# Expert weights in whole matrices: two-megabyte loads for gate, up and down

## The chip, the cores and the metric

The kernel runs on one core of a Trainium2 chip. TensorE (PE in the profile) multiplies matrices, ScalarE (ACT) and VectorE (DVE) do the elementwise work, and SyncE (SP) issues nearly all DMA loads, which sixteen DMA engines carry from HBM into SBUF. The metric is the device time of one execution in microseconds. Three runs of the kernel before gave 1538.45, 1539.95 and 1541.85 us; the median is 1539.95 us.

## The reference

The kernel computes three transformer layers on 256 tokens of width 1024, in fp32. The third ends in a mixture of 32 experts, two per token, and that is the part in question:

```python
def expert_block(args):
    xb, e = args
    return (jax.nn.silu(xb @ w1[e]) * (xb @ w3[e])) @ w2[e]
ys = lax.map(expert_block, (xs, block_e)).reshape(n_rows, d)
ys = ys * row_w[:, None].astype(h.dtype)
return jnp.zeros((t, d), h.dtype).at[row_tok].add(ys)
```

`w1` (gate) and `w3` (up) of an expert are 1024 x 512 floats, `w2` (down) is 512 x 1024: 2 MB each, 6 MB an expert and 192 MB in all (MB is 1,048,576 bytes here). Every expert's weights are read, and each is used once.

## The kernel before

Everything is written for the engines by hand, each engine with its own program, with semaphores between them. The experts come last. Their weights go through slots of SBUF, 1 MB each (128 partitions x 8 KB): ten slots of the ring that earlier layers used (`R`, 0 to 9) and nine more (10 to 18) in room that becomes free. An expert takes six loads (`LOADS`), numbered `j` = 0 to 5: the first half of the gate matrix, the first half of up, the second half of gate, the second half of up, and the two halves of down. `order` lists them expert after expert; for the last two experts both gate/up pairs come ahead of both down pairs. Expert `b` is counted from 0, so that the ninth is expert 8.

How a matrix is laid out matters. Gate and up are viewed as `(p k) n -> p k n` with k = 8: partition p holds rows 8p to 8p+7, which lie 16 KB in one piece in HBM. A half takes four of the eight rows, so that each partition's piece is 8 KB long and every other 8 KB is skipped. Down is cut in its rows: each half is 256 rows, two to a partition, and again 8 KB a partition.

`more_load` (L2756) makes one such load. SP issues the loads strictly in the order of the list (L3552 to L3569). Ahead of a load it waits until the earlier occupant of the slot has been used: `load.after.used` is a count of the semaphore `X0.used`, which PE raises four times in an expert's gate and up step and twice in its down step (L3179, L3229). In the steady state the loads take the 18 slots of `turn` in rotation, so that a load waits for the load 18 places ahead of it.

PE's program for an expert is: gate and up (`pe_gate_up`, L3164), the return of the expert before to token order (`pe_back`), two transposes (`pe_turned`), now and then a gather of tokens, and down (`pe_down`, L3216). `landed` (L3154) makes PE wait for a load and returns the view from which the multiplying instructions read. In `pe_gate_up` PE waits for the first halves of gate and up, multiplies, waits for the second halves, multiplies. Each is 16 calls that show as 32 matrix instructions, four in different column strips at a time, with 32 tokens as the stationary operand and 256 weight columns as the moving one. `ACT` then copies out the sums, PE transposes, ACT and DVE form the hidden values `HT`, and PE multiplies them with down.

After expert 29 each engine comes to a branch (`where_crowded`, L3385), which reads a count and goes on with `pe_last`: gate and up of expert 30, then of 31, then their down steps, the return to token order and the last norm.

Of the kernel before, what the change touches and what calls it, by code (L numbers as in the profile page):

```python
# [4 lines left out]
F32 = mybir.dt.float32  # L5
# [13 lines left out]
N_EXP = 32  # L19
# [91 lines left out]
SLOTS = 10  # L111
# [43 lines left out]
def fm(ap, k):  # L155
    return ap.rearrange("p (k n) -> p k n", k=k)

def block_program(nc, A):
    def sem(name):  # L160
        return nc.alloc_semaphore(name)

    def at(name, shape, dt, off):
        return nc.alloc_sbuf_tensor_at(name, shape, dt, offset=BASE + off)
# [9 lines left out]
    def slot_at(k):  # L174
        return oR + 8 * KB * k if k < 8 else oW + 22 * KB + 8 * KB * (k - 8)
# [113 lines left out]
    d_ring = [sem(f"d_ring{k}") for k in range(SLOTS)]  # L289
# [40 lines left out]
    ring = Ring(SLOTS)  # L330
# [5 lines left out]
    def column_load(src, c0, n):  # L336
        v = src.rearrange("(k p) n -> p k n", p=128)
        return ring.plan(lambda e, k: e.dma_start(fm(R[k][:, 0:8 * n], 8), v[:, :, c0:c0 + n]).then_inc(d_ring[k], 16))
# [10 lines left out]
    def out_load(src, c0):  # L349
        lo, hi = pair_rows(src)  # L350
        rest = src[512:1024].rearrange("(k p) n -> p k n", p=128)

        def fill(e, k):
            dst = fm(R[k][:, :], 8)
            e.dma_start(dst[0:64, 0:4, :], lo[:, :, c0:c0 + 256]).then_inc(d_ring[k], 16)
            e.dma_start(dst[64:128, 0:4, :], hi[:, :, c0:c0 + 256]).then_inc(d_ring[k], 16)
            e.dma_start(dst[:, 4:8, :], rest[:, :, c0:c0 + 256]).then_inc(d_ring[k], 16)
        return ring.plan(fill, parts=3)
# [76 lines left out]
    for i in range(2):  # L435
# [18 lines left out]
        for c in range(4):  # L454
            load = out_load(A["w_out"][i], 256 * c)
# [4 lines left out]
        for half in range(2):  # L460
            first_of["gu", i, half] = len(tiles)
            for c in range(0, 1408, 256):
                n = min(256, 1408 - c)
# [8 lines left out]
                x = c // 256  # L472
# [25 lines left out]
    for j, (name, m) in enumerate(pieces):  # L498
        if name == "g":
            load = column_load(A["w_in_2"][0], 3584, 8)  # L500
            tiles.append(Tile([(load, 0, 8)], 36, 256))
        else:
            if m % 2 == 0:
                halves[name] = column_load(A["w_in_2"][0], column_of[name] + 128 * m, 256)
            load = halves[name]
# [22 lines left out]
    for i in range(2):  # L528
        for half in range(2):
            for m in range(11):  # L530
                g = 11 * (2 * i + half) + m
# [18 lines left out]
    for t, tile in enumerate(tiles):  # L550
        j = t - first_of["in2"]
# [421 lines left out]
    room, x, users = {}, 0, [0, 0, 0]  # L973
    first_third, t2 = first_of["in2"] + 5, first_of["out2"]
    fours[t2] = OUT2_ROOMS
    for t in range(N_TILES):
# [7 lines left out]
        else:  # L984
            x = 2 if t == first_third else x % (3 if first_third < t < t2 else 2)
# [1712 lines left out]
    def small(*shape):  # L2698
        n = int(np.prod(shape))
        ap = RT[:, used_columns[0]:used_columns[0] + n]  # L2700
        used_columns[0] += n
        if len(shape) == 2:
            ap = ap.rearrange("p (a b) -> p a b", a=shape[0])
        elif len(shape) == 3:
            ap = ap.rearrange("p (a b c) -> p a b c", a=shape[0], b=shape[1])
        return ap
# [4 lines left out]
    R1, RD, WGT, IDF = small(2), small(2), small(2, 2), small(2, 2)  # L2711
# [7 lines left out]
    w_src = (A["w1_2"][0], A["w3_2"][0], A["w2_2"][0])  # L2719
# [10 lines left out]
    LOADS = 6  # L2730

    def expert_view(b, j):

        src = w_src[(0, 1, 0, 1, 2, 2)[j]]
        if j < 4:
            return src[b].rearrange("(p k) n -> p k n", k=8)[:, 4 * (j // 2):4 * (j // 2) + 4, :], 4
        return src[b][256 * (j - 4):256 * (j - 4) + 256].rearrange("(p k) n -> p k n", k=2), 2

    X0 = Experts("e", 0, N_EXP, [])

    MORE = ((o2 + 8320, (s_mld, 24)), *((oS + 7840 + 8 * KB * q, (s_mm, t2 + 2)) for q in range(3)), (oH + 8 * KB, (s_mm, t2 + 5)),
            (oG, (s_mm, N_TILES)), (oX, (s_rtp, 1)), (oX + 8 * KB, (s_rtp, 1)), (oZ + 8 * KB, (s_r5, 3)))
    ONCE = 4
    d_more = [sem(f"d_more{q}") for q in range(len(MORE))]
    R += [at(f"R{SLOTS + q}", [128, 2048], F32, off) for q, (off, _) in enumerate(MORE)]
    latest = {}
    for q in range(len(MORE)):
        latest[SLOTS + q] = Load(SLOTS + q, 0, None)
# [3 lines left out]
    order = [(b, j) for b in range(N_EXP - 2) for j in range(LOADS)]  # L2753
    order += [(N_EXP - 2 + x, j) for js in (range(4), range(4, 6)) for x in range(2) for j in js]

    def more_load(l, k):  # L2756

        src, kn = expert_view(*order[l])
        landed_at = d_ring[k] if k < SLOTS else d_more[k - SLOTS]
        load = Load(k, latest[k].landed + 16, lambda e, k: e.dma_start(fm(R[k][:, :], kn), src).then_inc(landed_at, 16))  # L2760
        load.after, latest[k] = latest[k], load
        load.used = (X0.used, l + 1)
        ring.loads.append(load)
        X0.rooms.append((k, landed_at, load.landed))

    d_halves = sem("d_halves")
    HALVES = [at(f"RH{x}", [128, 2, 512], F32, off) for x, off in enumerate((oG + 10 * KB, oZ + 16 * KB))]

    d_parts = sem("d_parts")  # L2770
# [3 lines left out]
    def parts_load(l):  # L2774

        src, kn = expert_view(*order[l])
        read_by = Load(SLOTS + len(MORE) + 1, 0, None)
        read_by.used = (s_mlp, 4)

        def fill(e, k):  # L2780
            for x, pieces_of_row in enumerate(PARTS):
                n = 512 // len(pieces_of_row)
                for y, piece in enumerate(pieces_of_row):
                    e.dma_start(piece, src[:, x, n * y:n * y + n]).then_inc(d_parts, 16)

        load = Load(SLOTS + len(MORE) + 1, 16 * sum(len(p) for p in PARTS), fill)
        load.after, load.used = read_by, (X0.used, l + 1)
        ring.loads.append(load)
        X0.rooms.append((None, d_parts, load.landed))

    def part(k, g):
        row = PARTS[k]
# [2 lines left out]
    def halves_load(l):  # L2795

        b, j = order[l]
        src, kn = expert_view(b, j)
        read_by = Load(SLOTS + len(MORE), 0, None)
        read_by.used = (s_rtp, 2)  # L2800

        def fill(e, k):
            for x in range(2):
                e.dma_start(HALVES[x][:, :, :], src[:, 2 * x:2 * x + 2, :]).then_inc(d_halves, 16)

        load = Load(SLOTS + len(MORE), 32, fill)
        load.after, load.used = read_by, (X0.used, l + 1)
        ring.loads.append(load)
        X0.rooms.append((None, d_halves, 32))
        return l  # L2810

    for k in range(SLOTS):
# [2 lines left out]
    places = by_split[:4] + [third.slot, by_split[4], SLOTS, by_split[5]] + list(range(SLOTS + 1, SLOTS + ONCE)) + [fourth.slot]  # L2815
    places += by_split[6:] + list(range(SLOTS + ONCE, SLOTS + len(MORE)))
    parts_load(0)
    for l, k in enumerate(places):
        more_load(l + 1, k)
    in_halves = halves_load(len(places) + 1)  # L2820
    turn = [k for k in places if k != SLOTS + ONCE]
    for l in range(in_halves + 1, LOADS * N_EXP):
        more_load(l, turn[(l - in_halves - 1) % len(turn)])
    gain_follows = ring.loads[-LOADS * (N_EXP - 8)]
    X1 = Experts("x", N_EXP, N_EXTRA, [(l % SLOTS, d_ring[l % SLOTS], latest[l % SLOTS].landed + 16 * (l // SLOTS + 1))
                                       for l in range(LOADS * N_EXTRA)])

# [322 lines left out]
    def step_of(X, b, j):  # L3150

        return order.index((b, j)) if X is X0 else LOADS * b + j

    def landed(e, X, b, j):  # L3154
        slot, count, value = X.rooms[step_of(X, b, j)]
        e.wait_ge(count, value)
        if count is d_parts:
            return part
        if slot is None:
            return lambda k, g: HALVES[k // 2][:, k % 2, 256 * g:256 * g + 256]  # L3160
        w = fm(R[slot][:, :], 4 if j < 4 else 2)
        return lambda k, g: w[:, k, 256 * g:256 * g + 256]

    def pe_gate_up(e, X, b):  # L3164

        first = X is X0 and b == 0
        e.wait_ge(X.xg, 1 if first else 2 if X is X0 and b < 2 else less(X, 8 * (b // BATCH) + 8))
        if b:
            e.wait_ge(X.u, b)
        x = XG[b // BATCH % 2][:, :, CAP * (b % BATCH):CAP * (b % BATCH) + CAP]  # L3170
        for hf in range(2):
            if first and hf:
                e.wait_ge(X.xg, 2)
            w = [landed(e, X, b, 2 * hf), landed(e, X, b, 2 * hf + 1)]
            for k in range(4):
                for g in range(4):
                    mm = e.matmul(PS[4][32 * g:32 * g + 32, 0:256], x[:, 4 * hf + k, :], w[g // 2](k, g % 2),  # L3177
                                  start=(hf == 0 and k == 0), stop=(hf == 1 and k == 3))
                    if k == 3 and g % 2:  # L3179
                        mm.then_inc(X.used, 1)  # L3180
# [431 lines left out]
```

## Time and profile before

| what | value |
|---|---|
| median of three runs | 1539.95 us |
| profiled execution | 1540.99 us |
| its span, first to last instruction | 1538.6 us |
| PE busy over the span | 89% |
| mean granted clock of TensorE | 0.951 |
| DMA traffic | 392.39 MB (decimal), 160,651 packets |
| expert loads of 1 MB on SP's queue (two more in halves or parts) | 190 |

The span is cut into 40 slices of 38.5 us on the profile's page. PE's row there shows nine tenths or more up to the 31st slice or so and six or seven after it, while the DMA row shows nines from the 29th slice on.
### The profile page before, as it was taken

The numbers are of one execution on the slowest core, as the hardware profiler recorded it, in microseconds if no ns is written. First come the engines' busy times: TensorE is split into PE (matmuls) and PEld (weight loads), VectorE is DVE, ScalarE is ACT, GpSimd is POOL, SyncE is SP. The second block draws the span as 40 slices with busy tenths as digits, with TensorE's granted clock in tenths as the row PEclk, the third lists the DMA queues.
The fourth block names the chain that finished last, engine by engine and source line by source line (L and its number), as shares of the span: only waits on it lengthen the run. The fifth ranks groups of instructions, "written<-read, shape, count | busy, mean of one in ns | idle before, by whom it ended". The sixth has DMA issues, their size and how long they took to land.

```text
span 1538.6 us, 24557 instructions
## 1 busy us (share of the span) xinstructions
PE 1371.2 (89%) x10275; PEld 1037.6 (67%) x10275; DVE 699.4 (45%) x1272; ACT 512.1 (33%) x947; POOL 66.2 (4%) x74
## 2 busy tenths in 40 slices
PE   6999999999999999999999999999996677776664
PEld 3765668887878787757999998899753333333332
DVE  4336546675545444675655667677521101010111
ACT  4426433222122223654543445555411101100001
POOL 1040010000000001111000000000000000000000
PEclk9999999999999999999999999999999878778788
DMA  8990326545754343616666449356999999999996
GB/s 339 411 304 1 147 73 241 192 148 189 291 174 158 120 158 108 208 40 250 213 196 201 131 167 309 97 164 239 415 425 426 425 427 424 427 425 426 426 426 259
DMA packets 160651, 392.39 MB, mean 255 GB/s; under 512 B 11653, under 2 KB 125081, under 8 KB 127002
## 3 DMA queue, kind: packets, MB, share of 16 engines
q1 hardware_dynamic: 159962, 389.34, 66.6%
q8 instruction: 83, 1.36, 0.3%
q10 hardware_dynamic: 576, 1.44, 0.3%
q14 instruction: 30, 0.25, 0.0%
HBM read 389.71 MB, written 1.05 MB: 254 GB/s over the span
## 4 chain that ended last, share of the span: by engine, by line
PE 65%; DMA 24%; DVE 4%; ACT 4%; issue 2%; SPq 0%; DVEq 0%; ACTq 0%
DMA R<-in_w_dram 22%; PE ps L1072 15%; PE ps L1073 15%; PE ps L1080 15%; PE ps L3177 3%; PE ps L1123 2%; PE ps L671 2%; PE ps L1117 2%; PE ps L1118 2%; DMA R<-in_w_ada_dram 2%; PE ps L1573 1%; PE ps L1550 1%; PE ps L1518 1%; PE ps L1637 1%; PE ps L3227 1%
## 5 line engine op out<-in xcount | busy, mean ns | idle before, releaser
L1040 DVE TENSOR_TENSOR WL<-R,WH 128x1024 fp32r<-128x1024 f32 (+1 forms) x201 | 225.2, 1137 | 163.9 <-ACT WH L1030 163.9
L1072 PE MATMUL ps<-HH,WH 128*128 128x256 f32 (+2 forms) x872 | 273.1, 335 | 0.0
L3177 PE MATMUL ps<-R,XG 128*32 128x256 f32 x2016 | 169.5, 492 | 113.3 <-DMA R<-in_w_dram 107.7
L1073 PE MATMUL ps<-HL,WH 128*128 128x256 f32 (+2 forms) x872 | 269.5, 329 | 0.0
L1030 ACT ACTIVATE WH<-R 128x1024 fp32r<-128x1024 f32 (+1 forms) x201 | 189.9, 961 | 139.2 <-PE ps L1080 105.5
L3177 PEld LDWEIGHTS ps<-R,XG 128*32 128x32 f32 x2016 | 84.6, 136 | 190.2 <-issue 173.3
L1072 PEld LDWEIGHTS ps<-HH,WH 128*128 128x128 f32 (+1 forms) x872 | 164.0, 188 | 25.5 <-issue 8.6
L1073 PEld LDWEIGHTS ps<-HL,WH 128*128 128x128 f32 (+1 forms) x872 | 164.6, 189 | 16.5
L1080 PE MATMUL ps<-HH,WL 128*128 128x256 f32 (+2 forms) x872 | 164.9, 331 | 0.0
L1072 PE MATMUL ps<-GH,WH 128*128 128x512 f32 (+1 forms) x480 | 154.2, 340 | 1.4 <-ACT WH L1030 1.4
L1073 PE MATMUL ps<-GL,WH 128*128 128x512 f32 (+1 forms) x480 | 153.4, 339 | 0.0
L1080 PEld LDWEIGHTS ps<-HH,WL 128*128 128x128 f32 (+1 forms) x872 | 133.6, 187 | 17.8 <-issue 1.1
L3214 DVE TENSOR_TENSOR HT<-ps,SIL 128x128 f32<-128x128 f32 x32 | 9.3, 292 | 288.2 <-ACT SIL L3208 288.2
L3186 ACT ACTIVATE U<-ps 128x256 f32<-128x256 f32 x32 | 19.8, 619 | 322.2 <-PE ps L3177 322.2
L1072 PEld LDWEIGHTS ps<-GH,WH 128*128 128x128 f32 x480 | 90.3, 188 | 14.2 <-issue 3.5
L1073 PEld LDWEIGHTS ps<-GL,WH 128*128 128x128 f32 x480 | 90.2, 188 | 10.8
L1080 PE MATMUL ps<-GH,WL 128*128 128x512 f32 (+1 forms) x480 | 93.3, 340 | 0.0
L1080 PEld LDWEIGHTS ps<-GH,WL 128*128 128x128 f32 x480 | 75.6, 188 | 11.0
L1177 DVE SCALAR_TENSOR_TENSOR XT<-ps,MOD,XT 128x256 f32<-128x256 f32 x80 | 36.4, 481 | 92.3 <-PE ps L1080 92.3
L1855 ACT ACTIVATE GH<-TMP 128x512 fp32r<-128x512 f32 (+1 forms) x44 | 23.1, 525 | 138.7 <-DVE TMP L1865 138.7
L3227 PE MATMUL ps<-R,HT 128*32 128x256 f32 x1024 | 62.3, 382 | 4.5 <-DVE HT L3214 2.8
L693 DVE SCALAR_TENSOR_TENSOR R<-R,SC,R 128x2048 f32<-128x2048 f32 x28 | 65.1, 2346 | 0.0
(518 smaller groups left out, 1731.7 us busy)
## 6 DMA issues: line engine op xcount, KB each, us to landing
R<-in_w_dram SPq DMA_DIRECT2D x190, 1024.0 KB, 26.5
R<-in_w_ada_dram SPq DMA_DIRECT2D x72, 1024.0 KB, 7.9
R<-in_w_gate_up_dram SPq DMA_DIRECT2D x40, 1024.0 KB, 6.7
R<-in_w_in_dram SPq DMA_DIRECT2D x20, 1024.0 KB, 8.2
R<-in_w_down_dram SPq DMA_DIRECT2D x16, 768.0 KB, 4.3
R<-in_w_down_dram SPq DMA_DIRECT2D x16, 640.0 KB, 4.2
R<-in_w_in_dram SPq DMA_DIRECT2D x8, 512.0 KB, 7.3
R<-in_w_out_dram SPq DMA_DIRECT2D x16, 256.0 KB, 8.3
```

The costliest lines, as they stand in the source:

```text
L671: last = e.matmul(PS[6][32 * g:32 * g + 32, :], SC[:, k, :], R[load.slot][:, 512 * g:512 * g + 512], start=(k == 0), stop=(k == 7))
L693: e.scalar_tensor_tensor(sums[x][:, :], R[load.slot][:, :], SC[:, k, v:v + 1], sums[x][:, :], ALU.mult, ALU.add)\
L1030: last = e.activation(H, w, ACT.Copy)
L1040: last = e.tensor_tensor(L, w, H.bitcast(F32), ALU.subtract)
L1072: e.matmul(b[0:n, 0:N], H[:, k, 0:n], xh(k, N), start=(begins and k == ks[0]), stop=False)
L1073: e.matmul(b[0:n, 0:N], H[:, k, 0:n], xl(k, N), start=False, stop=False)
L1080: last = e.matmul(b[0:n, 0:N], L[:, k, 0:n], xh(k, N), start=False, stop=(k == K - 1))
L1117: e.matmul(b[:, 0:N], room[t0 + j][0][:, k, :], xh(k, N), start=(k == 0), stop=False)
L1118: e.matmul(b[:, 0:N], room[t0 + j][0][:, k, :], xl(k, N), start=False, stop=False)
L1177: e.scalar_tensor_tensor(XT[:, j, sl], bank_of(t)[:, sl], MOD[:, i, gate + j, col:col + 1], XT[:, j, sl], ALU.mult, ALU.add).then_inc(s_xr, 1)
L3177: mm = e.matmul(PS[4][32 * g:32 * g + 32, 0:256], x[:, 4 * hf + k, :], w[g // 2](k, g % 2), start=(hf == 0 and k == 0), stop=(hf == 1 and ...
L3227: mm = e.matmul(PS[6][32 * g:32 * g + 32, 0:256], HT[b % 2][:, 2 * hf + k, :], w(k, g), start=(hf == 0 and k == 0), stop=(hf == 1 and k == 1))
```

## The change

From expert 8 on, gate and up are loaded as whole matrices: one load of 2 MB, 16 KB a partition, in one piece of HBM for each partition. For experts 11 to 29 (`ALL_WIDE`) down is loaded whole as well, with k = 4: partition p holds rows 4p to 4p+3. Where down is whole, hidden value 4p + 2h + i has to come where 256h + 2p + i came before, and so `landed` hands out the gate and up columns in pairs, with a step of four columns: `(p x i) -> x p i` with x = 2 and i = 2.

A whole matrix takes a pair of neighbouring slots. There are seven pairs (`PAIRS`), starting at slots 12, 16, 0, 4, 2, 6 and 8, and whole loads take them in rotation. Down of experts 8, 9, 10, 30 and 31 stays in halves, each in a slot of its own (`SINGLE`). A whole load waits for whichever of the pair's two last occupants is used later. All else stays: the number and the order of the instructions of PE, ACT, DVE and POOL differ only in which tiles they read.

```diff
-    for l in range(in_halves + 1, LOADS * N_EXP):
+    for l in range(in_halves + 1, LOADS * WIDE_FROM):
         more_load(l, turn[(l - in_halves - 1) % len(turn)])
-    gain_follows = ring.loads[-LOADS * (N_EXP - 8)]
+    gain_follows = ring.loads[-1]
+    PAIRS = (12, 16, 0, 4, 2, 6, 8)
+    WIDE_FROM, ALL_WIDE = 8, range(11, N_EXP - 2)
+    SINGLE = {8: (11, 15), 9: (18, 10), 10: (9, 8), N_EXP - 2: (11, 15), N_EXP - 1: (18, 10)}
+    for l in range(LOADS * WIDE_FROM, LOADS * N_EXP):
+        b, j = order[l]
+        if j < 2:
+            wide_load(l + 2, b, j)
+        elif j == 4 and b in ALL_WIDE:
+            wide_load(l + 1, b, 2)
+        elif j >= 4 and b not in ALL_WIDE:
+            more_load(l, SINGLE[b][j - 4])
+    def wide_load(l, b, j):
+        k = PAIRS[len(wide) % len(PAIRS)]
+        src = w_src[j][b].rearrange("(p k) n -> p k n", k=4 if j == 2 else 8)
...
+        load.after = max((latest[k], latest[k + 1]), key=lambda x: x.used[1])
+        load.used = (X0.used, l + 1)
...
     def landed(e, X, b, j):
+        matrix, half, kn = (j % 2, j // 2, 4) if j < 4 else (2, j - 4, 2)
+        if X is X0 and (b, matrix) in wide:
+            slot, count, value = wide[b, matrix]
+            e.wait_ge(count, value)
+            w = fm(DOUBLE[slot][:, :], 2 * kn)
+            if matrix < 2 and (b, 2) in wide:
+                return lambda k, g: w[:, kn * half + k, :].rearrange("q (p x i) -> q x p i", x=2, i=2)[:, g, :, :]
+            return lambda k, g: w[:, kn * half + k, 256 * g:256 * g + 256]
```

On SP's queue 636 rows become 569, which is 67 fewer. The first place to look at is the step from expert 10 to expert 11. In the kernel before the queue there holds the six loads of expert 10 (slots 6, 2, 7, 10, 8, 11; the tile `R_54` is slot 0, `R_63` slot 9, `R_230` slot 10 and `R_238` slot 18) and then the first two of expert 11:

```order
L2760 DMA R_60<-in_w_2_dram 128x2048
L2760 DMA R_56<-in_w_2_dram 128x2048
L2760 DMA R_61<-in_w_2_dram 128x2048
L2760 DMA R_230<-in_w_2_dram 128x2048
L2760 DMA R_62<-in_w_2_dram 128x2048
L2760 DMA R_231<-in_w_2_dram 128x2048
L2760 DMA R_232<-in_w_2_dram 128x2048
L2760 DMA R_233<-in_w_2_dram 128x2048
```

The occupants for which expert 11's first two loads (`R_232`, `R_233`) wait are 18 loads back: the first halves of gate and up of expert 8.

In the changed kernel the same stretch is gate and up of expert 10 on the pairs 2 and 6 (`RD_243`, `RD_244`), its down halves on slots 9 and 8 (`R_63`, `R_62`), and then gate of expert 11 on the pair of slots 8 and 9 (`RD_245`) and its up on the pair 12 (`RD_239`):

```order
L2775 DMA RD_243<-in_w_2_dram 128x4096
L2775 DMA RD_244<-in_w_2_dram 128x4096
L2764 DMA R_63<-in_w_2_dram 128x2048
L2764 DMA R_62<-in_w_2_dram 128x2048
L2775 DMA RD_245<-in_w_2_dram 128x4096
L2775 DMA RD_239<-in_w_2_dram 128x4096
```

`RD_245` lies on the same slots as the two loads just ahead of it in the queue, and so it waits for the use of these two: the end of expert 10's down step.

The second place is PE's program there. In the kernel before, after the transposes and a gather, come down of expert 10 from two slots and gate and up of expert 11, first halves (`R_232`, `R_233`) and then second halves (`R_57`, `R_63`), each pair of rows four times over:

```order
L3194 MATMUL ps<-RES,U_186 128x128 x2
L3089 MATMUL ps<-SLOT_181,H2T 128x256 x2
L3227 MATMUL ps<-R_62,HT_189 32x256 x8
L3227 MATMUL ps<-R_231,HT_189 32x256 x8
L3177 MATMUL ps<-R_232,XG_180 32x256 x2
L3177 MATMUL ps<-R_233,XG_180 32x256 x2
...
L3177 MATMUL ps<-R_57,XG_180 32x256 x2
L3177 MATMUL ps<-R_63,XG_180 32x256 x2
```

In the changed kernel the same instructions read from one whole gate and one whole up matrix, this pair of rows eight times over, and down of expert 11 comes from one whole matrix (`RD_240`):

```order
L3230 MATMUL ps<-RES,U_186 128x128 x2
L3117 MATMUL ps<-SLOT_181,H2T 128x256 x2
L3263 MATMUL ps<-R_63,HT_189 32x256 x8
L3263 MATMUL ps<-R_62,HT_189 32x256 x8
L3213 MATMUL ps<-RD_245,XG_180 32x256 x2
L3213 MATMUL ps<-RD_239,XG_180 32x256 x2
...
L3263 MATMUL ps<-RD_240,HT_190 32x256 x16
```

The sequence of PE is the same; what moved is that the waits for second halves fall together with those for first halves, at the head of an expert's gate and up step.

## Rows read from the trace of the kernel before

**Rows 1.** The page's 40 slices: DMA busy in tenths, and GB/s.
```profile
DMA  8990326545754343616666449356999999999996
GB/s 339 411 304 1 147 73 241 192 148 189 291 174 158 120 158 108 208 40 250 213 196 201 131 167 309 97 164 239 415 425 426 425 427 424 427 425 426 426 426 259
```
**Rows 2.** Stretches: busy us per engine; clock, DMA share and GB/s end the row.
```profile
1150.00:1200.00 50.00, 35.60 (x500) 20.27 (x488) 8.73 (x23) 5.93 (x13) 0.00 (x0) 0.93 1.01 425
1300.00:1350.00 50.00, 34.76 (x408) 18.44 (x404) 6.09 (x16) 5.80 (x12) 0.00 (x0) 0.83 1.01 425
1450.00:1500.00 50.00, 31.14 (x392) 15.85 (x384) 5.55 (x15) 4.21 (x10) 0.00 (x0) 0.90 1.01 426
```
**Rows 3.** PE's waits from 1180 to 1500 us: total us, times, longest.
```profile
PE ps L3177 <- DMA R<-in_w_dram: 97.4, 42, 4.2
```
**Rows 4.** PE's timeline at expert 10: start us, us, instruction, idle before it.
```profile
1202.18 3.64 PE L3177 MATMUL ps<-R,XG 128*32 128x256 f32 x32 [3.99 <-DMA R<-in_w_dram]
1207.09 3.64 PE L3177 MATMUL ps<-R,XG 128*32 128x256 f32 x32 [1.26 <-DMA R<-in_w_dram]
1210.66 1.15 PE L3256 MATMUL ps<-Y,SBT 32*128 32x256 f32 x16
1212.97 1.93 PE L3227 MATMUL ps<-R,HT 128*32 128x256 f32 x32
1217.77 3.42 PE L3177 MATMUL ps<-R,XG 128*32 128x256 f32 x32 [2.87 <-DMA R<-in_w_dram]
```
**Rows 5.** SP's expert loads: issue in ns; issue to landing in us.
```profile
L2760 SPq DMA_DIRECT2D R<-in_w_dram x190: 327/2104/4512, 1019.7 to 1499.3; - x190
...
DMA to landing us min/median/max: 4.7/26.5/28.1
```
**Rows 6.** SP's waits for PE from 1100 us on: total us, times, longest.
```profile
SPq L2760 <- PE ps L3227: 78.5, 42, 8.1
SPq L2760 <- PE ps L3177: 70.2, 57, 2.2
```
**Rows 7.** The DMA view of single loads issued at 1019.7 and 1040.2 us.
```profile
R<-in_w_dram SPq DMA_DIRECT2D x1, 1024.0 KB, 5.2
...
R<-in_w_dram SPq DMA_DIRECT2D x1, 1024.0 KB, 6.6
```
**Rows 8.** The DMA view from 945 to 972 us, 40 slices: rows of 1 KB.
```profile
GB/s 388 384 387 387 379 350 373 334 352 349 357 387 385 388 381 387 388 388 382 385 385 388 385 388 385 384 164 36 21 0 24 0 0 12 50 202 344 370 382 205
DMA packets 7763, 7.86 MB, mean 291 GB/s; under 512 B 127, under 2 KB 7760, under 8 KB 7760
```
**Rows 9.** A short stretch, columns as in group 2.
```profile
1180.00:1185.00 5.00, 3.60 (x50) 1.89 (x42) 1.52 (x4) 0.97 (x3) 0.00 (x0) 1.00 1.02 433
```
**Rows 10.** PE's timeline at experts 6 and 7, and at the end.
```profile
1151.16 3.63 PE L3177 MATMUL ps<-R,XG 128*32 128x256 f32 x64
...
1162.66 1.93 PE L3177 MATMUL ps<-R,XG 128*32 128x256 f32 x32 [1.97 <-DMA R<-in_w_dram]
...
1166.84 1.93 PE L3227 MATMUL ps<-R,HT 128*32 128x256 f32 x32
...
1503.75 5.51 PE L3177 MATMUL ps<-R,XG 128*32 128x256 f32 x64 [5.54 <-issue]
...
1515.49 1.93 PE L3177 MATMUL ps<-R,XG 128*32 128x256 f32 x32 [2.92 <-DMA R<-in_w_dram]
...
1521.93 1.15 PE L3256 MATMUL ps<-Y,SBT 32*128 32x256 f32 x16 [0.61 <-DVE Y L3235]
1523.01 1.07 PE L3227 MATMUL ps<-R,HT 128*32 128x256 f32 x16
1525.22 1.07 PE L3227 MATMUL ps<-R,HT 128*32 128x256 f32 x16 [1.14 <-DMA R<-in_w_dram]
```
**Rows 11.** The chain that ended last, before the last load: start us, us.
```profile
1498.26 0.97 SPq L2760
1499.27 25.91 DMA R<-in_w_dram
```

More of the change, by code:

```diff
@@ L2737, in expert_view @@
         return src[b][256 * (j - 4):256 * (j - 4) + 256].rearrange("(p k) n -> p k n", k=2), 2
-    X0 = Experts("e", 0, N_EXP, [])
+    X0 = Experts("e", 0, N_EXP, [None] * (LOADS * N_EXP))
     MORE = ((o2 + 8320, (s_mld, 24)), *((oS + 7840 + 8 * KB * q, (s_mm, t2 + 2)) for q in range(3)), (oH + 8 * KB, (s_mm, t2 + 5)),
@@ L2746, in block_program @@
     R += [at(f"R{SLOTS + q}", [128, 2048], F32, off) for q, (off, _) in enumerate(MORE)]
+    PAIRS = (12, 16, 0, 4, 2, 6, 8)
+    DOUBLE = {k: at(f"RD{k}", [128, 4096], F32, slot_at(k) if k < SLOTS else MORE[k - SLOTS][0]) for k in PAIRS}
+    WIDE_FROM, ALL_WIDE = 8, range(11, N_EXP - 2)
+    SINGLE = {8: (11, 15), 9: (18, 10), 10: (9, 8), N_EXP - 2: (11, 15), N_EXP - 1: (18, 10)}
     latest = {}
@@ L2763, in more_load @@
         ring.loads.append(load)
-        X0.rooms.append((k, landed_at, load.landed))
+        X0.rooms[l] = (k, landed_at, load.landed)
+    def wide_load(l, b, j):
+        k = PAIRS[len(wide) % len(PAIRS)]
+        src = w_src[j][b].rearrange("(p k) n -> p k n", k=4 if j == 2 else 8)
+        landed_at = d_ring[k] if k < SLOTS else d_more[k - SLOTS]
+        load = Load(k, latest[k].landed + 16, lambda e, k: e.dma_start(fm(DOUBLE[k][:, :], 4 if j == 2 else 8), src).then_inc(landed_at, 16))
+        load.after = max((latest[k], latest[k + 1]), key=lambda x: x.used[1])
+        load.used = (X0.used, l + 1)
+        beside = Load(k + 1, latest[k + 1].landed, None)
+        beside.used = load.used
+        latest[k], latest[k + 1] = load, beside
+        ring.loads.append(load)
+        wide[b, j] = (k, landed_at, load.landed)
+    wide = {}
     d_halves = sem("d_halves")
@@ L2788, in parts_load @@
         ring.loads.append(load)
-        X0.rooms.append((None, d_parts, load.landed))
+        X0.rooms[l] = (None, d_parts, load.landed)
     def part(k, g):
@@ L2808, in halves_load @@
         ring.loads.append(load)
-        X0.rooms.append((None, d_halves, 32))
+        X0.rooms[l] = (None, d_halves, 32)
         return l
```

## The prediction

> **What bounds the kernel now.** I read the 40 slices of the page first. From the 29th on (1077 us) the DMA row shows nines and the rate stands at 415 to 427 GB/s until the loads run out [rows 1]. Then the stretches: from 1150 to 1500 us the DMA share is 1.01 at 425 to 426 GB/s, while PE is busy 31 to 36 of 50 us [rows 2]. PE's waits say the same from the other side: 97.4 us of waiting for expert loads from 1180 to 1500 us, in 42 waits [rows 3]. So from about expert 7 on, the time is bytes over rate. At 426 GB/s a load of 1 MB (1,048,576 bytes) takes 2.46 us, a whole matrix 4.92 us and an expert 14.8 us. What counts is whether the change alters the rate, whether it ever leaves the DMA engines without work, and whether PE needs longer after the last landing. A load lands 26.5 us after its issue (median), which is some eleven loads queued ahead [rows 5]; therefore SP's waits for used slots, up to 8.1 us each, cost nothing today [rows 6].
>
> **What the larger loads give.** Counting the diff, 48 gate and up matrices (experts 8 to 31) and 19 down matrices (11 to 29) become whole: 67 loads for 134, which is also the difference of SP's rows, 134 MB in all, or 134 x 2.46 = 330 us of the transfer. Pieces of 16 KB take the place of pieces of 8 KB. What a piece costs apart from its bytes I take from the only stretch with rows of nearly one small size: 1 KB rows go at about 385 GB/s [rows 8], so one of the sixteen engines needs 42.6 ns for a piece of 1,024 bytes; at 426 GB/s it needs 307.7 ns for 8,192 bytes. The straight line through both is 4.7 ns for a piece plus 37.0 ns for 1,024 bytes. Two pieces of 8 KB take 615.4 ns, one of 16 KB then 610.7: 0.8% less, over 330 us **-2.6 us**. Bounds: 0, since no row shows a 16 KB piece of a load and a hidden cost would save nothing; and -5.3 us, if whole matrices went at the fastest short stretch of the trace, 433 GB/s against 426, 1.6% [rows 9]. I take the line.
>
> The Trainium skill (DMA: Bandwidth & Descriptors, section "Where 436 GB/s comes from") puts the ceiling of the SBUF ports at 435.2 GB/s; by it the gain could be 330 x (1 - 426/435.2) = 7.0 us at most. The rows neither reach that rate nor exclude it.
>
> The number of loads is another matter than their pieces. A lone 1 MB load lands 5.2 us after its issue [rows 7], 2.7 us more than its transfer. If that were paid per load, 67 loads fewer would save some 180 us. It isn't: with eleven loads queued and a DMA share of 1.01, the next load's bytes fill that time [rows 2, 5]. The Trainium skill (DMA: Bandwidth & Descriptors, section "Anatomy of one DMA — SWDGE (gpsimd) path") gives a fixed cost of about 2.0 us per DMA, by which the kernel would gain an estimated 134 us; the lone load agrees with such a cost, the queue at 1.01 does not pay it.
>
> **What the larger loads take.** Buffers in rotation go from 18 single slots to seven pairs. In the steady state that is enough. Whole load n waits for load n-7. Gate and up of expert b are used 5.5 us after up lands (64 instructions that begin at the lower clock, [rows 10]); at that moment the next load to be issued still has about four whole loads ahead of it, nearly 20 us of work. Down is used some 4.2 us later, with about five still ahead. Single halves of experts 8 and 9 wait for expert 7's down step at worst, which ends at 1168.8 us [rows 10]; gate and up of expert 8 are queued by then and last until about 1177 us. These waits cost nothing.
>
> One place is different. Gate of expert 11 is put on slots 8 and 9, which hold expert 10's two down halves, the last loads ahead of it in the queue. SP therefore waits there for the end of expert 10's down step, and everything issued before has landed by then: **the DMA engines run dry**. Behind the waiting instruction stand all other loads. Counted from the landing of expert 10's up matrix (1207.1 us, [rows 4]):
> - 5.5 us for its gate and up step, 64 instructions after an idle stretch of about 5 us. The row at 1503.75 us is such a case, 5.51 us after 5.54 us idle; it began at the lower clock [rows 10].
> - 4.2 us from the end of this step to the end of down: 1210.73 to 1214.90 us now [rows 4].
> - 0.3 us for SP to issue (327 ns at least, [rows 5]).
> - 5.2 us until a first megabyte would land in an empty queue [rows 7], and 2.5 us for the second.
>
> That makes 17.7 us until gate of expert 11 has landed. In an unbroken queue it would be down of expert 10 and then this gate, 2 x 4.92 = 9.8 us. The difference is **+7.8 us**. From there the transfer runs unbroken but late. Bounds: if PE were at the full clock throughout (3.63 us for 64 instructions, [rows 10]) and the lone load took 4.7 us [rows 5], it is 5.4 us. If every instruction of the step ran at the lower clock (2 x 3.64, [rows 4]), SP took 1.0 us [rows 11] and the lone load 6.6 us [rows 7], it is 11.7 us. I take 7.8, the case with the idle time nearest to that of expert 10. Nothing covers this: PE waits for the same loads.
>
> **PE's side.** With whole matrices PE starts an expert's gate and up step when up lands, where the second half lands now, and has 64 instructions to do instead of 32. That is 1.9 to 3.6 us later per expert. Per 14.8 us PE needs 5.5 + 4.2 = 9.7 us from up's landing, so it waits for every expert still; cost 0. At the end, up of expert 31 lands where the row at 1515.49 us starts. All 64 instructions at the full clock, as that row has it after 2.92 us of idle time, end at 1519.1 us. The transposes take it to 1520.4; down of 30, a DVE step of 0.6 us and the return take it to 1524.1, and the first half of 31's down to 1525.2 us, just when the last load lands [rows 10]. Cost 0, bound +3.6 us if the step starts and stays at the lower clock. Below nothing it cannot go, since the last down half is still read only after it lands.
>
> For experts 11 to 29 PE reads gate and up columns in pairs, 8 of every 16 bytes. No row shows such a read. If it took twice as long, these steps would take 7.3 us at the full clock and the chain 11.5 of 14.8 us: hidden. Only expert 29 is near the end, and would push expert 30's step by some 2 us. I take 0. The Trainium skill (SBUF — State Buffer, section "Door 1: The DMA port swizzle (why `[64,N]` ≈ `[32,N]`)") says that reads keep full bandwidth if at least two accesses fall in each 16-byte line. Pairs of fp32 values just meet this, so by it the price is 0 as well.
>
> The load of the norm's gain moves one place forward in SP's queue, which costs nothing.
>
> **The sum.** The profiled execution took 1540.99 us, 2.4 us beyond its span of 1538.6. With -2.6 and +7.8 it becomes 1546.2 us. It lay 1.04 us above the median of the runs, so the median goes from 1539.95 to **1545.1 us**.
>
> **Rivals.**
> - *Whole matrices go faster than the line says*, and the gain pays for the gap. The place is the 330 us of whole loads. The two end equal at 426 x 330 / (330 - 7.8) = 436 GB/s with my gap, and at 433 with the smallest gap of 5.4. For it speaks the stretch at 433 [rows 9], and that gate and up are read today with every other 8 KB skipped, whose price no row isolates. Against it: nothing in the trace holds 433 for longer. At 433 GB/s and a gap of 5.4 us the time is 1540.0; with 433 and 7.8 it is 1542.5. For a win beyond the bound of measurement even 436 GB/s (-7.6) with the smallest gap, 1537.8, would not do.
> - *The gap is longer or PE late at the end*: lower clock through expert 10 and a slow restart (11.7 us), no gain from the pieces: 1551.7. With the cold last step as well, 1555.3. For it speaks that expert 10's two halves both ran at the lower clock [rows 4]; against it, that a longer unbroken step came up to speed [rows 10].
> - *Loads cost by number*, against the rows as said: 1539.95 - 180 + 7.8 = about 1368 us.
>
> **Chances.** The measurement of this kernel can tell about 0.2%, 3.1 us, from no change. My case, 1543.1 to 1549 us: 0.60. A longer gap or a late end, 1549 to 1556: 0.13. Whole matrices faster, so that it comes out within 0.2%: 0.20; so fast that it wins by more: 0.06. Loads by number: 0.01. So slower 0.73, the same 0.20, faster 0.07. The range for 8 in 10 reaches from 1541.0, into the rival with the faster rate, to 1552.0.
>
> **What would show it.** In the profile after: one stretch near 1212 to 1219 us in which the DMA engines move nothing, right after expert 10's down halves, with SP waiting for PE's down step (once, for about 5 us), and all later experts shifted by nearly 8 us; a rate of 429 to 430 GB/s in full stretches beyond 1230 us; PE's expert step as one block of 64 instructions of 5 to 6 us; the last down half starting right at its landing. I would be wrong if no such empty stretch showed, if the rate came to 433 or more, or if PE began to work through an expert in more than 14.8 us.

## The result and the profile after

| | before | changed |
|---|---|---|
| median | 1541.30 us (8 runs, 1538.45 to 1543.74) | 1545.97 us (8 runs, 1543.50 to 1548.00) |
| ratio | | 1.0029, 95% interval 1.0020 to 1.0038 |
| profiled execution | 1540.99 us | 1544.14 us |
| its span | 1538.6 us | 1542.2 us |

The changed kernel is slower by 0.29%, or 4.7 us between the medians; 5.2 us were forecast. (The median of before is 1541.30 us over its eight runs; the first three, known at the time of the prediction, had 1539.95.) Medians and ratios here and below are of fast runs; one slow run, of e6_whole_to_the_end (2605.19 us), is left out.

The page's slices of the changed kernel, DMA busy in tenths and GB/s, stand against [rows 1]:

```profile
DMA  8990316545854433716665459257999799999996
GB/s 338 411 298 5 153 66 249 191 140 195 296 176 145 133 144 108 215 32 249 213 215 183 129 184 304 83 173 276 413 425 430 329 430 429 430 428 431 430 429 269
```

Two things are new. Where there was an unbroken row of nines, the 32nd slice now has a 7 and 329 GB/s. And the slices that were at 424 to 427 GB/s are at 428 to 431. The stretches say the same; in each row the DMA share and GB/s come last [rows 2]:

```profile
1200.00:1230.00 30.00, 12.56 (x162) 7.33 (x154) 2.75 (x7) 1.46 (x3) 0.00 (x0) 0.77 0.73 300
1300.00:1350.00 50.00, 34.11 (x406) 19.48 (x410) 4.56 (x12) 4.38 (x9) 0.00 (x0) 0.83 1.01 430
1450.00:1500.00 50.00, 33.90 (x402) 17.48 (x398) 4.56 (x12) 3.89 (x8) 0.00 (x0) 0.81 1.01 431
```

How the hole comes about is read from four views. First the DMA view from 1195 to 1235 us, one number for each microsecond:

```profile
GB/s 442 426 410 410 492 393 410 434 418 385 426 401 262 147 66 0 0 0 0 0 0 229 262 410 426 442 442 426 442 442 393 475 442 377 459 459 393 426 442 410
```

From 1210 to 1216 us nothing moves, with slopes on both sides. Then SP's timeline around it (start us, us, issues):

```profile
1172.99 4.28 SPq L2764 DMA_DIRECT2D R<-in_w_dram  x2
1215.19 23.78 SPq L2775 DMA_DIRECT2D RD<-in_w_dram  x10
```

SP issued expert 10's down halves from 1173 us on and nothing more until 1215.19 us. That it waited for PE's down step is in SP's waits from 1100 us on (total us, times, longest):

```profile
SPq L2775 <- PE ps L3213: 197.0, 20, 15.6
SPq L2775 <- PE ps L3263: 97.5, 19, 37.9
SPq L2764 <- PE ps L3263: 44.8, 11, 17.4
```

The longest wait for the down step, 37.9 us, is this one. In the kernel before SP waited for PE too, 148.7 us in these two groups and never over 8.1 us at a time [rows 6]; what costs time here is not that SP waits but that the queue ended before the wait did. The other waits show the reverse: 197.0 us for gate and up steps, none over 15.6 us, and one of 17.4 us ahead of a single half, with no second hole. The first load after the hole, gate of expert 11, landed 7.8 us after its issue (SP's first issue from the chain that ended last, then the DMA view):

```profile
1215.19 0.33 SPq L2775
RD<-in_w_dram SPq DMA_DIRECT2D x1, 2048.0 KB, 7.8
```

PE's timeline closes the ring, against [rows 4] (the first row, of expert 7, is for later):

```profile
1161.50 3.44 PE L3213 MATMUL ps<-R,XG 128*32 128x256 f32 x32 [2.40 <-DMA R<-in_w_dram]
...
1205.61 5.35 PE L3213 MATMUL ps<-RD,XG 128*32 128x256 f32 x64 [4.50 <-DMA RD<-in_w_dram]
1210.88 1.15 PE L3292 MATMUL ps<-Y,SBT 32*128 32x256 f32 x16
...
1213.19 1.93 PE L3263 MATMUL ps<-R,HT 128*32 128x256 f32 x32
1228.07 6.34 PE L3213 MATMUL ps<-RD,XG 128*32 128x256 f32 x64 [12.95 <-DMA RD<-in_w_dram]
```

Expert 10's down step ends at 1215.12 us, SP issues 0.07 us later, and expert 11 starts at 1228.07 us after 12.95 us of waiting. From one expert's start to the next it is 22.46 us here, where 6 MB take 14.63 us at 430 GB/s: 7.8 us lost.

The end of the kernel is as it was [rows 10]:

```profile
1518.85 3.66 PE L3213 MATMUL ps<-RD,XG 128*32 128x256 f32 x64 [1.91 <-DMA RD<-in_w_dram]
...
1528.52 1.07 PE L3263 MATMUL ps<-R,HT 128*32 128x256 f32 x16 [0.21 <-DMA R<-in_w_dram]
```

Expert 31's 64 instructions run at the full clock (3.66 us, granted clock 1.00), and PE is ready 0.21 us ahead of the last landing. From that landing to the end of the span it is 13.7 us, before it was 13.4.

### The profile page after: what moved, and what is told of

The parts are those of the page before. It is cut to its first block, busy times and chain, and to the rows that moved or that the text cites. A ratio compares the mean times of both kernels' runs of the same rounds, so it can differ in the third digit from the quotient of the medians.

```text
span 1542.2 us, 24490 instructions
## 1 busy us (share of the span) xinstructions
PE 1361.3 (88%) x10275; PEld 1039.1 (67%) x10275; DVE 699.7 (45%) x1272; ACT 511.9 (33%) x947; POOL 65.7 (4%) x74
## 4 chain that ended last, share of the span: by engine, by line
PE 67%; DMA 22%; DVE 4%; ACT 4%; issue 2%; SPq 1%; DVEq 0%; ACTq 0%
DMA RD<-in_w_dram 16%; PE ps L1072 15%; PE ps L1073 15%; PE ps L1080 15%; PE ps L3213 5%; DMA R<-in_w_dram 4%; PE ps L1123 2%; PE ps L671 2%; PE ps L1117 2%; PE ps L1118 2%; DMA R<-in_w_ada_dram 2%; PE ps L1573 1%; PE ps L1550 1%; PE ps L3263 1%; PE ps L1518 1%
## 5 line engine op out<-in xcount | busy, mean ns | idle before, releaser
L3213 PE MATMUL ps<-RD,XG 128*32 128x256 f32 x1536 | 133.4, 519 | 126.6 <-DMA RD<-in_w_dram 120.8
L3213 PEld LDWEIGHTS ps<-RD,XG 128*32 128x32 f32 x1536 | 71.7, 144 | 187.7 <-issue 177.0
L822 POOL TENSOR_TENSOR TMP<-TMP,TMP 128x512 f32<-128x512 f32 (+1 forms) x20 | 27.9, 1394 | 651.2 <-DVE TMP L809 626.4
## 6 DMA issues: line engine op xcount, KB each, us to landing
R<-in_w_dram SPq DMA_DIRECT2D x56, 1024.0 KB, 12.6
```

## The experiments

The theory: the change costs one empty stretch of the DMA engines, because a single wait is uncovered, and gains by larger pieces. Rivals: the time goes to the reads in pairs or to PE's later start; the gain comes from something other than the pieces. Each ratio is to the kernel before, run beside it on the same chip.

| run | median us | ratio | 95% interval | GB/s, 1300 to 1350 us |
|---|---|---|---|---|
| e1_no_gap | 1537.93 | 0.9974 | 0.9963 to 0.9985 | 430 |
| e2_halves_in_pairs | 1541.67 | 0.9997 | 0.9985 to 1.0009 | 425 |
| e3_gap_alone | 1546.79 | 1.0031 | 1.0021 to 1.0040 | 426 |
| e4_4kb_pieces | 1545.03 | 1.0018 | 1.0007 to 1.0029 | 420 |
| e5_down_in_halves | 1538.78 | 0.9982 | 0.9969 to 0.9995 | 428 |
| e6_whole_to_the_end | 1539.05 | 0.9983 | 0.9971 to 0.9995 | 430 |
| e7_wait_covered | 1538.02 | 0.9989 | 0.9977 to 1.0002 | 429 |

The kernel before had medians of 1541.18 us beside the first four and 1540.76 us beside the last three.

The traces give a second measure, with less scatter, since it leaves out what happens ahead of the changed loads. Two starts of PE hang on a landing in every kernel: the step on expert 7's second halves, which are loaded alike everywhere, and the step for which expert 31's up matrix has to be complete. Between them lie the same bytes. (One profiled execution of each; before and changed are in [rows 10] and in the lines above.)

| kernel | expert 7's wait ends, us | expert 31's wait ends, us | between, us | against before, us |
|---|---|---|---|---|
| before | 1162.66 | 1515.49 | 352.83 | |
| changed | 1161.50 | 1518.85 | 357.35 | +4.52 |
| e1_no_gap | 1165.37 | 1515.16 | 349.79 | -3.04 |
| e2_halves_in_pairs | 1163.86 | 1516.68 | 352.82 | -0.01 |
| e3_gap_alone | 1165.49 | 1523.01 | 357.52 | +4.69 |
| e4_4kb_pieces | 1162.40 | 1519.39 | 356.99 | +4.16 |
| e5_down_in_halves | 1163.48 | 1514.09 | 350.61 | -2.22 |
| e6_whole_to_the_end | 1163.92 | 1513.69 | 349.77 | -3.06 |
| e7_wait_covered | 1162.01 | 1511.89 | 349.88 | -2.95 |

The three kernels e1, e6 and e7, which load the same pieces up to expert 31's up matrix and have no hole, agree within 0.11 us.

**e1_no_gap** takes the wait away by other slots:

```diff
-    SINGLE = {8: (11, 15), 9: (18, 10), 10: (9, 8), N_EXP - 2: (11, 15), N_EXP - 1: (18, 10)}
+    SINGLE = {8: (11, 15), 9: (18, 10), 10: (11, 15), N_EXP - 2: (11, 15), N_EXP - 1: (18, 10)}
```

> The changed kernel with one number pair altered: expert 10's down halves go on slots 11 and 15 instead of 9 and 8, so that gate of expert 11 waits for nothing recent. Theory (one empty stretch of the DMA engines costs 7.8 us, the 16 KB pieces give 2.8 us back): the empty stretch is gone and the time is 2.8 us below the kernel before (ratio 0.998), 7.8 us below the changed kernel. Rival 1 (the time is lost to the reads in pairs and to PE starting later, the empty stretch only shifts waiting): the time stays 4 to 5 us above the kernel before. Rival 2 (the rate has nothing to do with the pieces): equal to the kernel before.

The hole is gone. The stretch that had 300 GB/s in the changed kernel:

```profile
1200.00:1230.00 30.00, 19.13 (x232) 10.96 (x228) 3.04 (x8) 2.92 (x6) 0.00 (x0) 0.84 1.01 428
```

The time is 0.26% below the kernel before, 4.0 us with an interval of 2.3 to 5.7; 2.8 were expected, and the stretch from expert 7 to expert 31 gives 3.0. Against the changed kernel it is 8.0 us between the medians, which were not taken side by side, and 7.6 us in that stretch, where 7.8 were expected. Rival 1 falls, since the reads in pairs and PE's late start are all still there. This version beats both kernels.

**e2_halves_in_pairs** is e1_no_gap with each whole matrix fetched by two loads:

```diff
-        load = Load(k, latest[k].landed + 16, lambda e, k: e.dma_start(fm(DOUBLE[k][:, :], 4 if j == 2 else 8), src).then_inc(landed_at, 16))
+        kn = 2 if j == 2 else 4
+
+        def fill(e, k):
+            to = fm(DOUBLE[k][:, :], 2 * kn)
+            for y in range(2):
+                e.dma_start(to[:, kn * y:kn * y + kn, :], src[:, kn * y:kn * y + kn, :]).then_inc(landed_at, 16)
+        load = Load(k, latest[k].landed + 32, fill)
```

> As e1_no_gap, with the same slots and the same waits, but each whole matrix is fetched by two loads of 1 MB, each with 8 KB a partition. Theory (the gain is that of the pieces): the rate in full stretches falls from 429.5 to 426 GB/s and the time is 2.8 us above e1_no_gap, equal to the kernel before within 0.5 us. Rival (the gain comes from the new rotation of slots and the later issue, not from the pieces): the time and the rate stay those of e1_no_gap.

```profile
1300.00:1350.00 50.00, 34.41 (x436) 19.45 (x432) 4.85 (x13) 5.83 (x12) 0.00 (x0) 0.86 1.01 425
```

The rate is back at that of before and so is the time, within 0.01 us in the stretch from expert 7 to expert 31. The new rotation of slots gives nothing by itself. Nor does it show a price that every other 8 KB is skipped, which the prediction named for its first rival: the halves of down skip here, and did not before. What this run does not separate is the size of the pieces from the number of loads; e4 does.

**e3_gap_alone** puts the one wait into the kernel before:

```diff
+        if l == LOADS * 11:
+            load.after = ring.loads[-1]
         ring.loads.append(load)
```

> The kernel before, with only one wait changed: the first load of expert 11 waits for the use of the last load of expert 10. Theory: one empty stretch of the DMA engines; PE's last half step of expert 10 (3.6 us at the lower clock, 1.9 at the full one), 4.2 us to the end of down, 0.3 to issue and 5.2 to the first landing, less the two loads of 2.46 us that would have landed meanwhile and the one that is transferred anyway: 3.6 + 4.2 + 0.3 + 5.2 - 7.4 = 6.0 us slower than the kernel before (4.3 at the full clock). Rival (the queue's reserve covers such a wait, and the changed kernel lost its time elsewhere): less than 1 us.

SP's timeline and PE's:

```profile
1216.47 18.74 SPq L2760 DMA_DIRECT2D R<-in_w_dram  x16
```

```profile
1209.65 1.93 PE L3179 MATMUL ps<-R,XG 128*32 128x256 f32 x32 [1.41 <-DMA R<-in_w_dram]
...
1215.34 1.07 PE L3229 MATMUL ps<-R,HT 128*32 128x256 f32 x16 [0.45 <-DMA R<-in_w_dram]
1224.38 3.64 PE L3179 MATMUL ps<-R,XG 128*32 128x256 f32 x32 [7.97 <-DMA R<-in_w_dram]
```

A wait of one load, with no whole matrices at all, makes the kernel slower by 4.8 us (interval 3.2 to 6.2). The half step came at the full clock here (1.93 us, granted clock 1.00), for which 4.3 us were expected and not 6.0. In the timeline it is 14.7 us from the landing of the last half of gate and up to the next expert's start, where 9.8 would be unbroken: 4.9 us. So the price is the wait's, and it is smaller than in the changed kernel since PE, which needs only half a step after the last landing, comes sooner to the point that SP waits for. It comes so soon that it waits 0.45 us for the last down half itself; the expectation had left that wait out, and from the half step's end to the end of down it is 4.8 us where the expectation took 4.2.

**e4_4kb_pieces** is the kernel before with smaller pieces in the same loads:

```diff
+        b, j = order[l]
+        if b >= 8 and j < 4:
+            src, kn = w_src[j % 2][b].rearrange("(p a h k) n -> p h a (k n)", a=2, h=2, k=2)[:, j // 2, :, :], 2
...
-                    mm = e.matmul(PS[4][32 * g:32 * g + 32, 0:256], x[:, 4 * hf + k, :], w[g // 2](k, g % 2),
+                    mm = e.matmul(PS[4][32 * g:32 * g + 32, 0:256], x[:, 4 * (k // 2) + 2 * hf + k % 2 if X is X0 and b >= 8 else 4 * hf + k, :], w[g // 2](k, g % 2),
```

> The kernel before, with the halves of gate and up from expert 8 on cut otherwise: a half takes rows 0, 1, 4 and 5 of a partition's eight (or 2, 3, 6 and 7), so that a load of 1 MB comes in pieces of 4 KB instead of 8 KB. Number and size of the loads, slots and waits are the same. Theory (4.7 ns a piece): 8 more pieces per engine in each of 96 loads, 96 x 8 x 4.7 ns = 3.6 us slower, the rate 1.5% lower while such loads pass, about 421.5 GB/s over an expert. Rival (the cost goes by the number of loads): no change.

```profile
1300.00:1350.00 50.00, 35.31 (x392) 18.63 (x392) 4.85 (x13) 5.72 (x12) 0.00 (x0) 0.76 1.02 420
1350.00:1400.00 50.00, 35.19 (x398) 18.57 (x394) 5.79 (x15) 4.38 (x9) 0.00 (x0) 0.76 1.02 421
```

The packets between 1240 and 1480 us, in the kernel before, the changed one and e4:

```profile
DMA packets 14018, 102.20 MB, mean 426 GB/s; under 512 B 1559, under 2 KB 1559, under 8 KB 1559
DMA packets 7084, 103.15 MB, mean 430 GB/s; under 512 B 787, under 2 KB 787, under 8 KB 787
DMA packets 22086, 101.05 MB, mean 421 GB/s; under 512 B 1539, under 2 KB 1539, under 8 KB 17995
```

420 to 421 GB/s where 421.5 were expected, and 0.18% slower, 2.8 us (1.1 to 4.5; expected 3.6); the stretch from expert 7 to expert 31 is 4.2 us longer. The packets have the lengths of the pieces, and the number of loads is unchanged (so is that of the packets under 512 B, which the changed kernel halved with its loads). So it is the pieces that cost.

**e5_down_in_halves** is e1_no_gap without whole down matrices, and so without reads in pairs:

```diff
-    WIDE_FROM, ALL_WIDE = 8, range(11, N_EXP - 2)
-    SINGLE = {8: (11, 15), 9: (18, 10), 10: (11, 15), N_EXP - 2: (11, 15), N_EXP - 1: (18, 10)}
+    WIDE_FROM, ALL_WIDE = 8, ()
+    SINGLE = {b: ((11, 15), (18, 10))[b % 2] for b in range(8, N_EXP)}
```

> As e1_no_gap, but no down matrix is whole: all down halves go on slots 11 and 15 or 18 and 10 by turns, and so no gate or up column is read in pairs. Theory (the reads in pairs cost nothing, the pieces count): 96 MB instead of 134 in 16 KB pieces, so two thirds of the gain, about 2 us below the kernel before and 0.8 us above e1_no_gap; about 428.5 GB/s over an expert. Rival (the reads in pairs or the whole down load cost something that the gain hides): at or below e1_no_gap.

0.18% below the kernel before (2.8 us, 0.8 to 4.8), at 428 GB/s, between the rates of before and of e1_no_gap. The 0.8 us that should separate it from e1_no_gap lie inside both intervals of the times, but the stretch from expert 7 to expert 31 shows them: 350.61 against 349.79 us. The rival, by which it should be no slower than e1_no_gap, falls. It also needs a price of the pairs, and the changed kernel's trace has none at the lower clock. There four weight loads, one for each of four multiplying instructions, start every 0.43 us, with plain columns (expert 8) as with pairs (expert 29), at a granted clock of 0.50 in both places:

```profile
1177.03 0.22 PEld L3213 LDWEIGHTS ps<-RD,XG 128*32 128x32 f32 x4 [0.20 <-issue]
1177.46 0.22 PEld L3213 LDWEIGHTS ps<-RD,XG 128*32 128x32 f32 x4 [0.20 <-issue]
...
1495.00 0.22 PEld L3213 LDWEIGHTS ps<-RD,XG 128*32 128x32 f32 x4 [0.21 <-issue]
1495.43 0.22 PEld L3213 LDWEIGHTS ps<-RD,XG 128*32 128x32 f32 x4 [0.21 <-issue]
```

**e6_whole_to_the_end** makes the last two experts' down whole as well:

```diff
-    WIDE_FROM, ALL_WIDE = 8, range(11, N_EXP - 2)
-    SINGLE = {8: (11, 15), 9: (18, 10), 10: (11, 15), N_EXP - 2: (11, 15), N_EXP - 1: (18, 10)}
+    WIDE_FROM, ALL_WIDE = 8, range(11, N_EXP)
+    SINGLE = {8: (11, 15), 9: (18, 10), 10: (11, 15)}
```

> As e1_no_gap, but down of experts 30 and 31 is whole too, and their gate and up columns are read in pairs. Theory: the last load is 2 MB and the first half of the last down step (1.07 us) can no longer run ahead of its landing, so the end comes 1.0 us later than in e1_no_gap; expert 31's gate and up step, which runs at the full clock, takes 3.7 us as with plain columns. Rival (reads in pairs take twice as long at the full clock): that step takes 7.3 us.

```profile
1513.69 3.85 PE L3213 MATMUL ps<-RD,XG 128*32 128x256 f32 x64 [2.33 <-DMA RD<-in_w_dram]
...
1523.36 1.93 PE L3263 MATMUL ps<-RD,HT 128*32 128x256 f32 x32 [1.01 <-DMA RD<-in_w_dram]
```

At the full clock (granted clock 1.00) the step with pairs takes 3.85 us, against 3.66 with plain columns, and not 7.3. After the last landing PE needs 1.93 us for down where e1_no_gap needs 1.07, and from that landing to the end of the span it is 14.5 us where e1_no_gap has 13.6: the end comes 0.9 us later, 1.0 were expected. Between the medians it is 1.1 us slower than e1_no_gap; the two intervals overlap, so that this is read from the timeline and not shown by the times.

**e7_wait_covered** is the changed kernel with two pairs of numbers exchanged; the wait stays, but stands behind loads that it doesn't wait for:

```diff
-    SINGLE = {8: (11, 15), 9: (18, 10), 10: (9, 8), N_EXP - 2: (11, 15), N_EXP - 1: (18, 10)}
+    SINGLE = {8: (11, 15), 9: (9, 8), 10: (18, 10), N_EXP - 2: (11, 15), N_EXP - 1: (18, 10)}
```

> The changed kernel with the down slots of experts 9 and 10 exchanged: expert 9 takes slots 9 and 8, expert 10 takes 18 and 10. Gate of expert 11 still waits on slots 8 and 9, now for the end of expert 9's down step, while expert 10's 6 MB stand ahead of it in the queue, some 10 us of which are still to come by then. Theory (only an uncovered wait costs): no empty stretch, the time of e1_no_gap. Rival (the wait itself, or the slots 8 and 9 as a pair, cost the time): the time of the changed kernel, 0.3% above the kernel before.

SP's timeline, PE's timeline and the stretch:

```profile
1172.71 4.44 SPq L2764 DMA_DIRECT2D R<-in_w_dram  x2
1201.88 29.07 SPq L2775 DMA_DIRECT2D RD<-in_w_dram  x10
```

```profile
1206.61 5.35 PE L3213 MATMUL ps<-RD,XG 128*32 128x256 f32 x64 [4.79 <-DMA RD<-in_w_dram]
...
1221.27 5.11 PE L3213 MATMUL ps<-RD,XG 128*32 128x256 f32 x64 [5.14 <-DMA RD<-in_w_dram]
```

```profile
1200.00:1230.00 30.00, 20.07 (x264) 11.64 (x266) 3.04 (x8) 3.48 (x7) 0.00 (x0) 0.89 1.00 428
```

SP still stands idle for some 25 us, in the same place of its queue and for the same slots, but issues 4.7 us before expert 10's up matrix has landed. From expert 10 to expert 11 it is 14.66 us, 7.8 us less than in the changed kernel, and the rate does not drop. The ratio excludes that of the changed kernel; it does not exclude 1. Seven of its runs took 1537.04 to 1538.14 us and five 1541.92 to 1543.06; what parts them is not shown. That it has the speed of e1_no_gap, as expected, rests on the stretch from expert 7 to expert 31, 349.88 us against 349.79.

## Why the prediction was right

- *What bounds the kernel.* PE's waits and the full DMA share were read rightly: every experiment without a hole moved in time as it did in rate (e1, e2 and e4 to e7).
- *The gap, +7.8 us.* Its steps against the trace: gate and up 5.35 us (5.5 taken), from its end to the end of down 4.16 (4.2), from there to the end of SP's first issue 0.40 (0.3). What remains until expert 11's start is 12.55 us for 4 MB; 5.2 and three further megabytes of 2.46 were 12.6 (the gate matrix landed 7.8 us after its issue, 7.7 taken). In sum 22.46 us from start to start; e7 has 14.66 for the same stretch without the gap, which makes 7.8. That it fits to the tenth is partly luck: the block of 64 was taken from one row, and such blocks vary by over a microsecond here, and so does the undisturbed stretch (16.21 us in e1). Over the whole stretch from expert 7 to expert 31 the changed kernel loses 7.5 us to e7 and 7.6 to e1. That e1 and e7 agree with the gain of the pieces alone leaves no other cost of the change to be seen, and e3 shows that a single wait of this kind costs time by itself.
- *The larger pieces, -2.6 us.* From 425 to 426 GB/s the rate rose to 429 to 431. By 430 against 426 it is 0.9% of 330 us, 3.1 us. The stretch from expert 7 to expert 31 gives 3.0 us (e1 against before). As a difference of times it is 4.0 us in e1 (2.3 to 5.7) and 3.7 us between the medians of e1 and e2. The mechanism was right and the price of a piece somewhat small: 4.7 ns for a piece and engine were taken, and that stretch makes it 5.4 ns in e4, 5.7 in e1 and 5.8 in e5 (768, 536 and 384 pieces per engine more or fewer than before). In the text the line through the two sizes is given as 37.0 ns for 1,024 bytes; 265.1 ns over 7,168 bytes is 37.9, and 37.0 for 1,000. The 610.7 ns for a piece of 16 KB was worked out with 37.9 and stands.
- *The sum.* 7.8 - 2.6 = 5.2 was forecast, 4.7 us came between the medians (3.1 to 5.9 by the ratio's interval), and 4.5 in the stretch from expert 7 to expert 31, where the gap was 0.3 smaller and the gain 0.4 larger than taken. In the spans it is only 3.6 us, since the profiled execution of the changed kernel had come to expert 7 earlier: its wait there ends at 1161.50 us, against 1162.66 before [rows 10]. That wait hangs on no changed load.
- *The end and the reads in pairs, 0.* Right for the end: 0.21 us of reserve at the last landing. The pairs have no price at the lower clock; at the full one they cost 0.2 us for 64 instructions (3.85 against 3.66 us), which is little beside PE's wait of some 4 us or more ahead of each such step.
- *The signs to look for.* The hole was there once and where it was forecast, the block of 64 took 4.9 to 6.5 us for experts 8 to 30, and the rate came out at the forecast 429 to 430 or one above. Two signs were off in size. SP was to wait for the down step once and for about 5 us; it waited 37.9 us, of which only the last six or so had nothing moving, and 18 more times under cover. And the later experts were not all shifted by nearly 8 us: counted from expert 7, expert 12 started 7.2 us later than before (1243.29 against 1237.27 us, and 1.16 us by which this execution had come earlier to expert 7) and expert 31 4.5, as the pieces gave time back. Of the 433 GB/s and the loads that cost by their number nothing was seen.

That the wait's price depends on PE's clock at that moment stood in the bounds (5.4 us at the full clock, 11.7 at the lower). The changed kernel's block took 5.35 us, between the two levels; e3's half step ran at the full clock, and its gap of 4.9 us came out nearer to the lower of the two values given, 4.3 and 6.0.

## What to carry to other kernels

Where a stream of loads is the bound, a wait on its queue is free as long as the loads already issued outlast it (some 25 us in e7), and costs its uncovered rest plus the restart of an empty queue otherwise (7.5 us in the changed kernel, 4.7 in e3). When a rotation of buffers is changed, the step from the old rotation to the new one is the place to check: for every load ask what it waits for and how many bytes stand between the two in the queue. Here one pair of numbers decided between 0.3% slower and 0.3% faster.

Longer contiguous pieces gave a small gain here even at a DMA share of 1.01 (3.0 us of 353), and that share does not show it; GB/s does. And where times scatter by more than the effect, two starts in the trace that hang on the same landings in every kernel can still tell it.

## What the runs showed of the hardware

In these runs the DMA rate follows the length of the contiguous pieces far above a kilobyte: 385 GB/s at 1 KB [rows 8], 420 to 421 with two thirds of the bytes in 4 KB pieces (e4), 425 to 426 at 8 KB, 429 to 431 at 16 KB. The prediction's line, drawn through the first and the third of these, gives 421.7 and 429.3 for the other two; the price of a piece is 4.7 ns by that line and 5.4 to 5.8 ns by the stretches. The 1 KB rows are other loads at another place in the kernel. The DMA share reads 1.01 or 1.02 in all the stretches of 50 us with the last three.

An instruction that multiplies costs the same at the lower clock when its moving operand takes every other pair of fp32 values as when it reads them in one piece: 0.43 us for four in different column strips in both cases. At the full clock (granted clock 1.00) 64 of them took 3.83 to 3.85 us with pairs (e1, e2 and e6) and 3.66 us without (e1, e5 and the changed kernel).
